# Second attention: the far maxima of queries 0 and 1 as two pieces, one at the unit's head, and out_low, out_high and q_high moved

## The diff under test

In units 2 to 7 the far piece of queries 0 and 1 (two groups of 256 context keys, reduced together) becomes two pieces of one group each. The first of them is taken at the head of the unit that makes them, ahead of the near piece; the second stands where the whole piece stood. On DVE the low part of the outputs (`out_low`) goes ahead of the second far piece's reduction and not behind it. On ACT the high part (`out_high`) goes from the unit's end to right behind the inverse, ahead of the exponentials of steps 4 and 5, and the rounding of queries (`q_high`) goes from behind the first two exponentials to the end of the unit before. Nothing else is changed.

```diff
--- before.py
+++ after.py
@@ -299,7 +299,10 @@
             far = [piece([(q, 0, NX, NC_), (q + 1, NC_, NX, NC_)], NC_, 0) for q in (0, 2)]
             ends = piece([(3, 0, 2 * P, 2 * P), (0, 2 * P, 0, 2 * P)], 2 * P, 1, [(0, 0), (3, 2)])
             near = [piece([(t, 0, (t - 1) * P, 3 * P)], 3 * P, 1, [(0, 0), (2, 2)]) for t in (1, 2)]
-            units.append(dict(j=j, q0=0, nq=NX, slots=3, pieces=[near[0], far[0], near[1], far[1], ends],
+            apart = [piece([(q, 0, NX, NC_)], NC_, 0) for q in range(2)]
+            units.append(dict(j=j, q0=0, nq=NX, slots=3,
+                              pieces=[near[0], far[0], near[1], far[1], ends] if j < 2 else
+                              [apart[0], near[0], apart[1], near[1], far[1], ends],
                               steps=[(4, 0, NX, None), (5, 0, NX, None), (0, 0, 2 * P, [(1, 2)]),
                                      (1, 0, 3 * P, [(0, 0), (2, 2)]), (2, P, 4 * P, [(1, 0), (3, 2)]),
                                      (3, 2 * P, 4 * P, [(2, 0)])]))
@@ -332,7 +335,7 @@
     return [(i + 2, a)] if i + 2 < n else []
 
 
-PIECES_AROUND = {0: ((), (0,)), 2: ((1,), (2,)), 4: ((3,), (4,))}
+PIECES_AROUND = {0: ((0,), (1,)), 2: ((2,), (3,)), 4: ((4,), (5,))}
 
 
 def pieces_around(i, a):
@@ -1566,20 +1569,19 @@
 
                     exponential(i, 0)
                     exponential(i, 1)
-                    if queries_at(1, i) is not None:
-                        q_high(1, queries_at(1, i))
                     if i + 1 < len(units):
                         minus_top(1, i + 1)
                     exponential(i, 2)
                     exponential(i, 3)
                     if i >= 1:
                         inverse(i - 1)
+                        out_high(i - 1)
                     exponential(i, 4)
                     exponential(i, 5)
                     if i + 1 < len(units):
                         sink_share(1, i + 1)
-                    if i >= 1:
-                        out_high(i - 1)
+                    if queries_at(1, i + 1) is not None:
+                        q_high(1, queries_at(1, i + 1))
 
                 for i, u in enumerate(units):
                     if L == 0:
@@ -1870,6 +1872,7 @@
                 if kind == "proj" and L == 1 and b["m"] == 9:
                     minus_top(1, 0)
                     sink_share(1, 0)
+                    q_high(1, queries_at(1, 0))
                 if n == 11:
                     linear_keys(0)
                 if n == 18:
@@ -2251,6 +2254,7 @@
 
                 def steps_by_two(i):
 
+                    taken(1, pieces_around(i, 0)[0])
                     if i >= 1:
                         evacuate(i - 1)
                     taken(1, pieces_around(i, 0)[1])
@@ -2262,9 +2266,9 @@
                     if i >= 1:
                         outputs(i - 1)
                     taken(1, pieces_around(i, 2)[1])
-                    taken(1, pieces_around(i, 4)[0])
                     if i >= 1:
                         out_low(i - 1)
+                    taken(1, pieces_around(i, 4)[0])
                     taken(1, pieces_around(i, 4)[1])
 
                 for i, u in enumerate(units):
```

## What the kernel has to compute

```python
def one(args):                       # one block of 128 queries
    n, qblk = args
    start = n * Q_BLOCK
    kb = lax.dynamic_slice_in_dim(kp, start, band, axis=1)
    vb = lax.dynamic_slice_in_dim(vp, start, band, axis=1)
    ...
    s_loc = jnp.einsum("bqhgd,bkhd->bhgqk", qblk, kb).astype(jnp.float32) * scale
    s_loc = jnp.where(valid, s_loc, -jnp.inf)
    s_ctx = jnp.einsum("bqhgd,bkhd->bhgqk", qblk, kc).astype(jnp.float32) * scale
    s_sink = jnp.broadcast_to(sink_l[None, :, :, None, None], s_loc.shape[:-1] + (1,))
    p = jax.nn.softmax(jnp.concatenate([s_loc, s_ctx, s_sink], axis=-1), axis=-1).astype(v.dtype)
    return (jnp.einsum("bhgqk,bkhd->bqhgd", p[..., :band], vb)
            + jnp.einsum("bhgqk,bkhd->bqhgd", p[..., band:band + s_ctx_len], vc))
```

## The kernel as it stood

| | |
|---|---|
| median of 3 runs | 1495.47 us (1495.46 to 1495.68) |
| the profiled execution's own time, its span | 1495.1 us, 1493.3 us |
| PE busy in the span | 1465.3 us (98%) |
| DVE, ACT, POOL busy in the span | 989.6, 704.8, 663.7 us |
| copies of the units' outputs out of PSUM (L2196), first and last of 8 | 1001.8 and 1088.8 us |
| 1015.88 to 1029.39 us, from one unit's copy to the next | 13.51 us |

### One profiled run, no edit

The page is one execution under the profiler, slowest core; times in us unless marked ns, Lnnn a source line. Parts: engine busy times, 40 slices in busy tenths (PEclk is TensorE's granted clock), DMA queues, the critical chain, the costliest instruction groups (busy, mean ns, idle before and its releaser), DMA issues.

```text
span 1493.3 us, 26237 instructions
## 1 busy us (share of the span) xinstructions
PE 1465.3 (98%) x10202; PEld 1271.2 (85%) x10202; DVE 989.6 (66%) x1500; ACT 704.8 (47%) x1229; POOL 663.7 (44%) x446
## 2 busy tenths in 40 slices
PE   6999999999999999999999999999999999999997
PEld 3888874478999989999899998866579999999997
DVE  5899877579778656476677746767624755456465
ACT  5645327762733424334242544345536464455365
POOL 0031026602657434343444524346745866456563
PEclk9999999999999999999999999999999999999999
DMA  9533110045234142244446221200012424224322
GB/s 375 216 132 99 45 43 1 2 169 179 92 103 152 59 140 86 71 170 134 172 155 216 76 96 51 77 30 1 1 58 99 127 72 135 85 82 138 99 86 85
DMA packets 51674, 157.04 MB, mean 105 GB/s; under 512 B 5568, under 2 KB 13120, under 8 KB 50016
## 3 DMA queue, kind: packets, MB, share of 16 engines
q1 hardware_dynamic: 51120, 155.17, 30.4%
q0 software_dynamic: 432, 0.20, 0.1%
HBM read 153.38 MB, written 2.10 MB: 104 GB/s over the span
## 4 chain that ended last, share of the span: by engine, by line
PE 71%; DVE 3%; issue 2%; ACT 2%; POOL 0%; DVEq 0%; ACTq 0%; POOLq 0%
PE psum L3527 31%; PE psum L3554 13%; PE psum L3560 7%; PE psum L2911 6%; PE psum L3486 4%; PE psum L3185 2%; PE psum L3499 2%; PE psum L2987 2%; PE psum L3081 1%; DVE mx L2109 1%; DVE product L1954 1%; PE psum L3010 0%; PE psum L3092 0%; PE psum L3153 0%; PE psum L3204 0%
## 5 line engine op out<-in xcount | busy, mean ns | idle before, releaser
L1189 POOL TENSOR_TENSOR flow<-fraw,fhi 128x512 fp32r<-128x512 f32 x168 | 232.7, 1403 | 100.0 <-ACT fhi L1659 90.4
L1659 ACT ACTIVATE fhi<-fraw 128x512 fp32r<-128x512 f32 (+1 forms) x272 | 163.3, 614 | 165.5 <-DMA fraw<-weights_dram 104.6
L3554 PE MATMUL psum<-gated,fhi 128*128 128x512 f32 (+1 forms) x1032 | 217.7, 355 | 0.1
L2911 PE MATMUL psum<-act,whi 128*128 128x512 f32 (+1 forms) x1008 | 215.5, 332 | 0.1
L1195 POOL TENSOR_TENSOR flow<-fraw,fhi 128x512 fp32r<-128x512 f32 (+1 forms) x96 | 125.7, 1328 | 180.5 <-ACT fhi L1659 179.9
L3554 PEld LDWEIGHTS psum<-gated,fhi 128*128 128x128 f32 x1032 | 169.2, 188 | 28.9 <-issue 0.4
L3527 PE MATMUL psum<-tlo,fhi 128*128 128x384 f32 (+1 forms) x608 | 187.9, 309 | 0.0
L3527 PE MATMUL psum<-thi,fhi 128*128 128x384 f32 (+1 forms) x608 | 187.8, 309 | 0.0
L2911 PEld LDWEIGHTS psum<-act,whi 128*128 128x128 f32 x1008 | 154.0, 189 | 20.9 <-issue 2.3
L2614 DVE SCALAR_TENSOR_TENSOR xT<-psum,mod,xT 128x512 f32<-128x512 f32 (+1 forms) x141 | 87.5, 654 | 95.8 <-PE psum L3560 95.8
L3527 PE MATMUL psum<-bhi,fhi 128*128 128x384 f32 (+1 forms) x456 | 140.6, 308 | 0.3 <-ACT staged L1699 0.3
(11 more groups left out here) (297 smaller groups left out, 3328.4 us busy)
## 6 DMA issues: line engine op xcount, KB each, us to landing
fraw<-weights_dram SPq DMA_DIRECT2D x88, 512.0 KB, 3.7
adr_late<-adat_dram SPq DMA_DIRECT2D x49, 512.0 KB, 3.6
raw<-weights_dram SPq DMA_DIRECT2D x44, 512.0 KB, 3.4
fraw<-weights_dram SPq DMA_DIRECT2D x64, 256.0 KB, 2.8
adr<-adat_dram SPq DMA_DIRECT2D x26, 512.0 KB, 4.5
ada_w<-ada_dram SPq DMA_DIRECT2D x8, 1024.0 KB, 13.3
fraw<-weights_dram SPq DMA_DIRECT2D x32, 192.0 KB, 2.5
xT<-x_in_dram SPq DMA_DIRECT2D x3, 1024.0 KB, 16.9
```

Source lines behind the costliest of these rows:

```text
L1189: nc.gpsimd.tensor_tensor(low_piece(L, j, x), weight_piece(L, j, x), high_piece(L, j, x).bitcast(F32), ALU.subtract).then_inc(sem("f_lo"), 1)
L1659: A(high_piece(L, j, x)[:, 0:cols], source, ACT.Copy).then_inc(sem("f_hi"), 1)
L2911: last = MM(out_[:, o:o + t1 - t0], w_, a_[:, t0:t1], start=k == order[0] and j == 0, stop=k == order[-1] and j == 2)
L3554: MM(ps, wh_, a_[:, t0:t1], start=k == 0 and i == 0, stop=False)
```

## A guess before measuring

PE was taken to bound the attention. The terms +2.5 us (unit 0), -1.4 us (units 1 to 5) and +0.4 us (units 6 and 7) gave +1.5 us, 1497.0 us, range 1494.6 to 1499.0.

## Measured

New time over old: 1.0061, so slower.

The changed kernel took 1504.2 us (median of 6 runs, 1502.81 to 1506.11), the kernel before 1495.2 us in the same comparison (6 runs, 1494.37 to 1495.68). The ratio is 1.0061, with a 95% interval of 1.0051 to 1.0071: slower by 9.0 us, where 1.5 us had been forecast and 1499.0 us was the upper end of the range. The profiled execution of the changed kernel took 1503.1 us, with a span of 1501.3 us.

The account below looks back on a forecast made before the run.

Parts of the forecast that it names:

- Unit 0: Head of the first unit: near piece waits 3.0 us longer, some 0.5 us comes back, a loss of about +2.5 us.
- only waits can change: Whole attention: PE's products stay as they are, so the change can alter only PE's waits; no separate size given.
- The 0.5 us that were to come back: First unit: half a piece fills an idle moment and the next near piece no longer waits, some 0.5 us regained.
- Units in the middle: Units 1 to 5: shorter far reduction ends the near piece's wait, net gain 0.28 us each, -1.4 us in all.
- the low part of the outputs would be short at its new place: Units 1 to 5: expected shorter than its 1.91 us beside POOL; if not, second far reduction delayed by 0.5 us.
- the half piece's price at the head: Head of units 1 to 5: the half piece waits about 0.1 us for the ends piece's reduction.
- Units 6 and 7: Last two units: high part of the outputs delays the last exponentials by 0.8 us, a small loss of +0.4 us.
- the term that was set at 0.2 us for each unit: Last two units: what PE feels of the 0.8 us delay of the last exponentials, perhaps 0.2 us each.

## Looking back

### Why the kernel became slower, and where the prediction went wrong

The main cause is what stood ahead of one small reduction in DVE's list. The change cuts one far piece (scores against the context, from which the maxima are made) into two half pieces and takes the first at the head of each unit, ahead of the near piece (scores in the window). All pieces share two banks, and PE starts one only when DVE has reduced the last, so the half piece's reduction stands between PE and the near piece, and whatever stands ahead of it in DVE's list holds PE up as well: in unit 0 a rotation of the keys, in the units in the middle the combination of the maxima. With the reduction ahead of the last rotation's product and sum, the combination behind it, and everything else of the change kept, the kernel took 1496.3 us, where the changed one took 1504.2 us; its ratio to the kernel before was 1.0007 (0.9998 to 1.0017) against 1.0061.

The prediction was +1.5 us and 9.0 us were measured. Of the 7.5 us between them the traces put 2.1 in unit 0, 4.3 in units 1 to 5 and 0.6 in the last two units, and 0.5 us lie outside the attention or in the scatter of the runs.

- **Unit 0: the wait was foreseen, its consequence was not.** The prediction put the near piece 3.0 us later, since the half piece's reduction has to follow the last rotation. It started 3.03 us later, counted from the first exponential, and 2.87 us of that PE stood idle. The prediction then gave this unit +2.5 us in all, and the stretch to the sum of its denominators grew by 4.57 us. The step that failed is that only waits can change: PE's granted clock fell from 1.00 to 0.50 behind the wait, and eight products with the values took 3.5 us instead of 1.98 us, another 1.5 us. The 0.5 us that were to come back did not: with the wait taken away, by moving the reduction ahead of the rotation's product and sum, the stretch was still 0.55 us longer than before. That one move of DVE's reduction brought the kernel to 1499.92 us, 4.2 us above the kernel before, and kept the clock at 1.00.
- **Units in the middle: the sign was wrong.** The prediction took a gain of 0.28 us in each of five units, because a shorter reduction ends the old wait of the second near piece, and the low part of the outputs would be short at its new place. Both happened: that wait is gone, and the low part took 0.75 us instead of 1.91 us. But a unit took 14.32 us instead of 13.51 us. The step that failed is the half piece's price at the head, set at 0.1 us, a wait for the ends piece's reduction alone. That wait was 0.18 us. Behind the reduction of the ends piece (the last of a unit's pieces), however, DVE first combines the maxima and then reduces the half piece, and the prediction left the combination out. In the kernel before, the combination started when POOL's additions were through and took 0.88 us. With the second near piece no longer waiting and the low part ended sooner, it fell beside these additions and took 1.65 us, and the near piece at the head waited 0.70 us. An estimate from these rows (1.65 less 0.88 us, against a wait of 0.70 us) puts all of that wait down to the lengthening; no run tests it apart from the order. With the combination behind the half piece's reduction a unit took 13.49 us, and the combination 0.87 us. Over four units this is 3.2 of the 9.0 us. Of the gain nothing was left even then, as 13.49 us is what a unit took before; only the stretch that leads into unit 6, at whose head no half piece stands, became shorter, by 0.30 us.
- **The combination beside POOL.** The Trainium skill, page "SBUF — State Buffer", section "SBUF: two separate sides", says that DVE and GpSimd share a pair of ports under an exclusive lock, and that a DVE operation with two inputs in SBUF waits while a GpSimd operation that reads SBUF has it. These traces agree: the combination and the low part, both with two inputs in SBUF, took 0.87 and 0.68 to 0.75 us or 1.65 to 1.87 and 1.91 to 2.19 us by where they fell in POOL's additions, while the reductions, which read PSUM, took 0.94 to 0.96 us (768 elements) and 1.21 to 1.23 us (1024 elements) throughout.
- **Units 6 and 7: right mechanism, undersized.** The prediction gave 0.4 us for the high part of the outputs ahead of the last exponentials. The time of the last two units grew by 1.02 us, and by 0.99 to 1.04 us in every kernel that had this move (18.72 to 18.77 us), but by 0.03 us in the one without it. PE stops 0.35 us for the exponentials in each of the two units. From the start of the products with the values around that stop to the start of the products of another kind behind them, 1.23 us became 1.65 us in unit 6 and 2.21 us became 2.78 us in unit 7, so the term that was set at 0.2 us for each unit measured 0.42 and 0.57 us.
- **The outputs' moves** are no main cause. With them taken back and the split kept, the kernel took 1503.59 us, ratio 1.0059 (1.0043 to 1.0076), so nearly all of the loss stayed. Made alone on the kernel before they cost 4.2 us, but by a collision that the changed kernel does not have: there the low part took 2.19 us and held up the second far reduction.
- **The sum.** 4.57 + 3.24 - 0.30 + 1.02 = 8.53 us in the attention, against 9.0 us between the medians. The remainder of 0.5 us is within the scatter of the changed kernel's runs (1502.81 to 1506.11 us).

What stays open is what exactly takes the clock down. When the products with the values filled most of the wait, PE was never idle for over 1.03 us at a time, and in the profiled execution the clock still fell to 0.50 a little later. The kernel took 1501.65 us, 5.9 us above before, and the profiled execution was its slowest, so how often the clock falls there is not shown. It stayed at 1.00 in the traces of all kernels where PE did not wait for this reduction.

### What to carry to other kernels

When pieces of work pass through one buffer, a smaller piece shortens the wait behind it, but also adds a turn of the buffer; before putting that turn elsewhere, list what stands ahead of its consumer there, in the consumer's own order. When an order changes, price each instruction of the engine by its new neighbours and not by its old duration: what comes earlier because a wait is gone may fall beside work that it used to follow. A wait of a few microseconds on a busy TensorE should be priced with the slow products behind it, here 1.5 us on top of 2.87 us.

### What the hardware showed beyond that

- The clock fell from 1.00 to 0.50 behind one idle time of 2.87 us, and in another kernel behind idle times of at most 1.03 us with PE busy for 1.65, 1.18 and 1.51 us of three stretches of 2 us. In the changed kernel and in this one it was back at 0.99 or 1.00 in the stretch from 998 to 1000 us. With the outputs' moves taken back it was 0.50 in all three stretches from 992 to 998 us, behind the same idle time of 2.87 us, and 1.00 from 1000 us on; there the time from the first exponential to the first sum of denominators was 24.98 us and not 24.00 us.
- DVE's two instructions that combine the maxima, 0.88 us together, took 1.65 us beside POOL's additions and up to 1.87 us in the kernel with the outputs' moves taken back.
